# Exps ahead of the turned copies on ScalarE, and scores ahead of the last weights on VectorE, in a decoder's attention stage

## The chip, the cores and the metric

One Trainium2 chip, one core of it. The metric is the device time of one launch in microseconds (us), lower is better. Four engines compute side by side: TensorE (PE; its weight loads are PEld), VectorE (DVE), ScalarE (ACT) and GpSimd (POOL). Each runs its own list of instructions in order and meets the others at semaphores; SyncE (SP) issues most DMA transfers.

## The reference, cut to what matters

The program is one step of a hybrid decoder layer: two SwiGLU blocks, RWKV7 and mLSTM heads, sparse attention (NSA) and attention over memory tokens, for a prompt of 1024 tokens and 64 sample tokens, all in float32. The change touches only the part of NSA in which the prompt's queries look at selected key blocks and at a sliding window:

```python
def _nsa_win_attend(q, qpos, kv, kpos):
    s = jnp.einsum('btgrd,bsgd->btgrs', q, kv[:, :, 0]) * dh ** -0.5
    mask = (kpos[None, :] >= 0) & (d >= 0) & (d < NSA_WINDOW)
    p = _masked_softmax(s, mask[None, :, None, None, :])
    return jnp.einsum('btgrs,bsgd->btgrd', p, kv[:, :, 1])
...
gt = jax.nn.sigmoid(gates + gate_b)
o = gt[..., 0:1] * o_c + gt[..., 1:2] * o_s + gt[..., 2:3] * o_w
```

There are 8 query heads, as G = 2 key heads with R = 4 queries each. The selected branch is the same with another mask; `o_c` is the compressed branch, whose weights exist already when this stage begins.

## The kernel before, in words

The launch runs through stages that are separated by barriers of all engines: dense blocks first, then the two stages that prepare NSA, then the attention stage (`at_pe`, `at_act`, `at_dve`, `at_gp`, `at_sp`), then the memory attention and the second dense block. The attention stage begins and ends at a barrier.

It works through 16 groups, k = 0 to 15. An even k is the selected branch (br = 0) and an odd k the window branch (br = 1) of the same tile of 128 queries, i = k // 2. A group has n = z - a tiles of 128 keys: i + 1 for the selected branch (1 to 8), at most 5 for the window. So n runs 1, 1, 2, 2, 3, 3, 4, 4, 5, 5, 6, 5, 7, 5, 8, 5. The rows of scores lie in `SSEL` for even groups and in `SWIN` for odd ones.

The loop of all engines is over steps (k, j), j = 0 to 3 (`at_steps`), with k from -1. A step does two things at once: it makes the scores of head r = j of group k + 1, and it turns and uses a third of the key tiles of group k:

- TensorE: `scores(k + 1, j)` (L3406) into four PSUM banks. In step 0 the first key tile of group k is turned (`turn`, L3417: four transposes for each g, into a ring of two PSUM banks); it waits for `weights_ready`, that is for all eight rows of weights of group k. For even k the compressed branch follows (`compressed`, L3434). In steps 1 to 3, for each of its tiles s: `turn(k, s + 1)` if there is one, then `value(k, s)` (L3427), which waits for the copy of tile s. A turn waits until its bank of the ring of two is read.
- VectorE: `prepare(k + 1, j)` (L3492) scales and masks the scores and finds the maximum, then raises `scores_ready`. `finish` (L3505, L3507, L3511) waits for the exps and multiplies them by the gate over their sum; it raises `weights_ready`. In step 0, `finish(k, 3)` comes before `prepare(k + 1, 0)`; in steps 1 to 3, `finish(k + 1, j - 1)` comes after `prepare(k + 1, j)`. `store` moves a finished tile out.
- ScalarE: in each step the turned tiles are copied out of PSUM first (L3464, two copies of 128x512 for each tile, into four buffers `PTT`), then the two exps of (k + 1, j) run (L3471), which wait for `scores_ready`.
- GpSimd builds the selected branch's mask for the next query tile (L3385, L3388) as soon as `prepare` of the last head of the present one is done.

Below, n is the number of key tiles of the group that is turned (k), and n' that of the group that is scored (k + 1).

Of the kernel before, what the change touches and what calls it, by code (L numbers as in the profile page):

```python
# [11 lines left out]
ACT = mybir.ActivationFunctionType  # L12
AX = mybir.AxisListType

P = 128
# [131 lines left out]
def build(nc, I, O):  # L147

    ctx = ExitStack()
    with ctx:  # L150
# [3 lines left out]
        def sem(name):  # L154
            return ctx.enter_context(nc.semaphore(name))
# [37 lines left out]
        scores_ready, exps_done, weights_ready = sem("scores_ready"), sem("exps_done"), sem("weights_ready")  # L193
# [3144 lines left out]
        am = arena.take(P, 4, 2, 3)  # L3338

        GROUPS = [(br, i) for i in range(8) for br in range(2)]  # L3340

        def keys_of(k):
            br, i = GROUPS[k]
            return (0 if br == 0 else max(0, i - 4)), i + 1

        def rows_p(k, g, r):
            return (SSEL if GROUPS[k][0] == 0 else SWIN)[:, g, r]

        def tiles_at(k, j):
            a, z = keys_of(k)  # L3350
            n = z - a
            return [] if j == 0 else list(range(a + n * (j - 1) // 3, a + n * j // 3))

        def turns_at(k, j):

            if k < 0:
                return []
            a, z = keys_of(k)
            return [(k, s) for s in ([a] if j == 0 else [t + 1 for t in tiles_at(k, j) if t + 1 < z])]

        def turned_by(k):
            return sum(2 * (keys_of(q)[1] - keys_of(q)[0]) for q in range(k + 1))

        def at_steps():
            return [(k, j) for k in range(-1, len(GROUPS)) for j in range(4)]
# [88 lines left out]
        def at_act(act):  # L3454
            a_ = act.eng
            for k, j in at_steps():
                for q, s in turns_at(k, j):
                    for g in range(2):
                        act.wait_ge(turned_full, act.due(turned_full))
                        n = act.counts[turned_full.name] - 1  # L3460
                        b = act.nt.next()
                        if n >= 4:
                            act.wait_ge(values_done, n - 3)
                        a_.copy(PTT[:, n % 4], b).then_inc(turned_read, 1)  # L3464
                if k + 1 < len(GROUPS):
                    a, z = keys_of(k + 1)
                    w = am[:, (4 * k + 4 + j) % 4]
                    act.wait_ge(scores_ready, act.due(scores_ready))
                    for g in range(2):
                        s = rows_p(k + 1, g, j)[:, 0:(z - a) * P]  # L3470
                        a_.activation(s, s, ACT.Exp, bias=w[:, g, 0:1], scale=-1.0, accum_out=w[:, g, 1:2]).then_inc(exps_done, 1)  # L3471

        def at_dve(v):
            e = v.eng

            def prepare(k, r):
                br, i = GROUPS[k]
                a, z = keys_of(k)
                w = am[:, (4 * k + r) % 4]
                if br == 0 and r == 0:  # L3480
                    v.wait_ge(masks_ready, v.due(masks_ready))
                if r == 0 and k >= 2:
                    v.wait_ge(turned_full, turned_by(k - 2))
                for c in range(0, (z - a) * P, BANK):
                    n = min(BANK, (z - a) * P - c)
                    for g in range(2):
                        mask = SM[:, g, c:c + n] if br == 0 else WM[:, (4 - (i - a)) * P + c:(4 - (i - a)) * P + c + n]
                        v.wait_ge(scores_full, v.due(scores_full))
                        if c:
                            v.wait_ge(scores_read, v.ns.n - 1)  # L3490
                        b = v.ns.next()
                        e.tensor_tensor_reduce(out=rows_p(k, g, r)[:, c:c + n], in0=b[:, 0:n], in1=mask,  # L3492
                                               scale=nrq[:, i, r, g:g + 1], scalar=(3e38 if c == 0 else w[:, g, 0:1]),
                                               op0=ALU.add, op1=ALU.min, accum_out=w[:, g, 0:1]).then_inc(scores_read, 1)
                v.wait_ge(scores_read, v.counts[scores_full.name])
                v.eng.sem_inc(scores_ready, 1)  # L3496
                if br == 0 and r == 3:
                    v.eng.sem_inc(masks_used, 1)

            def finish(k, r):  # L3500
                br, i = GROUPS[k]
                a, z = keys_of(k)
                w = am[:, (4 * k + r) % 4]
                v.wait_ge(exps_done, v.due(exps_done, 2))
                e.reciprocal(w[:, :, 2:3], w[:, :, 1:2]).then_inc(vector_done, 1)  # L3505
                v.wait_ge(vector_done, v.done(vector_done))
                e.tensor_tensor(w[:, :, 2:3], w[:, :, 2:3], NG[:, i, 3 * r + 1 + br:24:12].unsqueeze(2), ALU.mult).then_inc(vector_done, 1)  # L3507
                v.wait_ge(vector_done, v.done(vector_done))
                for g in range(2):
                    s = rows_p(k, g, r)[:, 0:(z - a) * P]  # L3510
                    ins = e.tensor_scalar(s, s, w[:, g, 2:3], None, ALU.mult)  # L3511
                    ins.then_inc(weights_ready, 1)

            def store(k):
                br, i = GROUPS[k]
                v.wait_ge(values_done, turned_by(k))
                b = v.no.next()
                if i >= 2:
                    v.wait_ge(heads_stored[i % 2], v.due(heads_stored[i % 2], 32))
                e.tensor_copy(OB_P[:, i % 2], b.rearrange("p (r c) -> p r c", r=4)).then_inc(heads_read, 1)  # L3520
                v.wait_ge(heads_read, v.done(heads_read))
                v.eng.sem_inc(heads_out, 1)

            for k, j in at_steps():
                if j == 0 and k >= 0:
                    finish(k, 3)
                if k + 1 < len(GROUPS):
                    prepare(k + 1, j)
                    if j:
                        finish(k + 1, j - 1)  # L3530
                if j == 1 and k >= 1 and GROUPS[k - 1][0] == 1:
                    store(k - 1)
            store(len(GROUPS) - 1)
# [631 lines left out]
        def _(eng):  # L4165
# [16 lines left out]
            eng.sem_inc(stage_ends, 1)  # L4182
            eng.wait_ge(stage_ends, act.met())
            at_act(act)
            eng.sem_inc(stage_ends, 1)
            eng.wait_ge(stage_ends, act.met())
# [55 lines left out]
        def _(eng):  # L4242
# [16 lines left out]
            eng.sem_inc(stage_ends, 1)  # L4259
            eng.wait_ge(stage_ends, v.met())  # L4260
            at_dve(v)
            eng.sem_inc(stage_ends, 1)
            eng.wait_ge(stage_ends, v.met())
# [46 lines left out]
```

## Time and profile before

| what | value |
|---|---|
| device time, median of 3 runs | 3940.38 us (3935.20 to 3948.24) |
| profiled execution: its own time | 3940.38 us |
| profiled execution: span of the trace | 3938.6 us |
| PE busy in the span | 3572.8 us (91%) |
| DVE, ACT, POOL busy | 1293.4 us (33%), 562.5 us (14%), 182.0 us (5%) |
| attention stage | 2332.7 to 2600.9 us of the span |

The span is the time between the first and the last instruction of the trace. A busy share is an average over stages that have different limits; for a change in one stage its own stretch of the trace is what counts. In the timelines the first number is the start, the second the length, and the bracket at the end is the idle time of the engine just before, with what ended it.

### The profile page before, as it was taken

Reading aid. Unit: us, or ns where it says so; the run is one execution under the profiler, and the core shown is the slowest. Engines: PE = TensorE matmul, PEld = TensorE weight load, DVE = VectorE, ACT = ScalarE, POOL = GpSimd, SP = SyncE. Lnnn points to the kernel's source line nnn. Section 1 sums busy time; section 2 is a strip of 40 time slices with the busy share of each in tenths; the row PEclk is TensorE's granted clock in tenths of the full one; section 3 lists DMA queues with packets and bytes.
Section 4 is the critical chain, followed back from the end, with each engine's and each line's share of the span. In section 5 each row is a group of like instructions: output and inputs, shape, how many; then the busy total and the mean of one; then the engine's idle time right before and its main releaser. Section 6 shows DMA issues by size and latency. Waiting matters only on the chain. (4 is left out here: it accounts for less than half of the span.)

```text
span 3938.6 us, 44108 instructions
## 1 busy us (share of the span) xinstructions
PE 3572.8 (91%) x18084; PEld 2321.9 (59%) x18084; DVE 1293.4 (33%) x3068; ACT 562.5 (14%) x1259; POOL 182.0 (5%) x282
## 2 busy tenths in 40 slices
PE   7999889999999999995989368978799999999998
PEld 4666565666567777673666154444556556656776
DVE  3444513223303323224544257733342123111111
ACT  1000011000011100002223126620111001000000
POOL 3111110000000000000011010000000000000000
PEclk8999999999899999996789659988999999999999
DMA  6565553232334332335334410050042333233443
GB/s 158 177 186 172 161 148 98 73 88 61 92 110 123 91 98 72 105 113 115 63 126 161 76 73 11 6 169 16 1 118 70 107 102 102 68 98 102 131 126 94
DMA packets 601301, 399.64 MB, mean 101 GB/s; under 512 B 90332, under 2 KB 578125, under 8 KB 596621
## 3 DMA queue, kind: packets, MB, share of 16 engines
q1 hardware_dynamic: 573020, 312.00, 29.0%
q0 software_dynamic: 13824, 67.12, 5.2%
q10 hardware_dynamic: 14256, 17.71, 1.3%
q8 instruction: 144, 2.36, 0.3%
q14 instruction: 57, 0.46, 0.0%
HBM read 364.80 MB, written 36.13 MB: 102 GB/s over the span
## 5 line engine op out<-in xcount | busy, mean ns | idle before, releaser
L400 PE MATMUL psum<-arena 128*128 128x384 f32 (+1 forms) x4224 | 1337.1, 474 | 25.8 <-DVE arena L535 15.9
L400 PEld LDWEIGHTS psum<-arena 128*128 128x128 f32 x4224 | 800.0, 192 | 493.6 <-issue 31.7
L410 PE MATMUL psum<-arena 128*128 128x384 f32 (+1 forms) x2112 | 660.7, 472 | 0.0
L410 PEld LDWEIGHTS psum<-arena 128*128 128x128 f32 x2112 | 399.4, 191 | 234.5 <-issue 3.8
L433 PE MATMUL psum<-arena 128*128 128x384 f32 (+3 forms) x816 | 272.8, 491 | 0.0
L549 DVE SCALAR_TENSOR_TENSOR arena<-arena,psum 128x384 f32<-128x384 f32 (+1 forms) x132 | 70.2, 532 | 581.7 <-ACT arena L487 581.5
L487 ACT ACTIVATE arena<-psum 128x384 f32<-128x384 f32 (+1 forms) x132 | 62.4, 473 | 1356.9 <-PE psum L400 1356.9
L565 DVE SCALAR_TENSOR_TENSOR arena<-psum,arena 128x384 f32<-128x384 f32 (+1 forms) x96 | 51.4, 536 | 505.1 <-PE psum L410 505.1
L433 PEld LDWEIGHTS psum<-arena 128*128 128x128 f32 (+1 forms) x816 | 153.8, 193 | 97.0 <-issue 21.2
L558 DVE TENSOR_TENSOR arena<-psum,arena 128x384 f32<-128x384 f32 (+1 forms) x132 | 70.7, 535 | 422.9 <-PE psum L400 422.0
L442 PE MATMUL psum<-arena 128*128 128x264 f32 (+3 forms) x576 | 135.1, 396 | 0.0
L3619 PE MATMUL psum<-arena 128*128 128x384 f32 (+1 forms) x384 | 127.8, 494 | 0.0
L442 PEld LDWEIGHTS psum<-arena 128*128 128x128 f32 (+1 forms) x576 | 107.9, 189 | 24.2 <-issue 2.8
L3492 DVE CUSTOM_DVE_ANT_0 arena<-psum,arena 128x512 f32<-128x512 f32 (+3 forms) x192 | 105.8, 601 | 44.5 <-PE psum L3406 41.0
L3417 PE MATMUL psum<-arena 128*128 128x128 f32 x528 | 77.8, 294 | 37.6 <-DVE arena L3511 37.3
L3619 PEld LDWEIGHTS psum<-arena 128*128 128x128 f32 x384 | 77.2, 203 | 49.4 <-issue 10.6
L3417 PEld LDWEIGHTS psum<-arena 128*128 128x128 f32 x528 | 60.9, 148 | 71.3 <-DVE arena L3511 45.0
L3471 ACT ACTIVATE arena<-arena 128x640 f32<-128x640 f32 (+7 forms) x128 | 93.2, 731 | 30.9 <-DVEq L3496 30.7
L467 ACT COPY arena<-psum 128x384 f32<-128x384 f32 (+6 forms) x87 | 37.0, 425 | 421.9 <-PE psum L433 280.2
L1370 PEld LDWEIGHTS psum<-arena 64*64 64x64 f32 x1832 | 65.5, 142 | 47.0 <-issue 28.3
L1370 PE MATMUL psum<-arena 64*64 64x64 f32 x1832 | 77.2, 231 | 16.5 <-DVEq L1225 15.8
L3406 PE MATMUL psum<-arena 64*128 64x512 f32 (+3 forms) x384 | 80.7, 513 | 8.9 <-DVEq L4259 7.3
(560 smaller groups left out, 3283.5 us busy)
## 6 DMA issues: line engine op xcount, KB each, us to landing
arena<-in_ffa_up SPq DMA_DIRECT2D x132, 512.0 KB, 5.3
arena<-in_ffb_up SPq DMA_DIRECT2D x132, 512.0 KB, 5.2
arena<-in_ffa_down SPq DMA_DIRECT2D x48, 704.0 KB, 4.7
arena<-in_ffb_down SPq DMA_DIRECT2D x48, 704.0 KB, 4.6
arena<-in_w_in SPq DMA_DIRECT2D x27, 1024.0 KB, 5.9
arena<-in_w_in SPq DMA_DIRECT2D x9, 1056.0 KB, 6.0
pT<-arena ACTq DMA_DIRECT2D x32, 192.0 KB, 5.2
arena<-xs SPq DMA_DIRECT2D x2, 2176.0 KB, 15.4
```

The costliest lines, as they stand in the source:

```text
L400: ins = mm(b[:, 0:n], w[:, g, k], hC[:, k, 0:n], start=(k == 0), stop=(k == KD - 1))
L410: ins = mm(b[:, 0:n], w[:, k], actT[:, k, 0:n], start=(k == 0), stop=(k == FH - 1))
L433: ins = mm(b[0:m, 0:n], w, hC[:, k, 0:n], start=(k == 0), stop=(k == KD - 1))
L442: ins = mm(b[0:m, 0:width_o], hC[:, k, r0 - c0:r0 - c0 + m], w[:, k], start=(k == 0), stop=(k == KD - 1))
L549: v.eng.scalar_tensor_tensor(out=sg[:, f % 2, 0:n], in0=sg[:, f % 2, 0:n], scalar=1.0, in1=g[:, 0:n], op0=ALU.add, op1=ALU.mult).then_inc( ...
L558: v.eng.tensor_tensor(actT[:, f % FH, 0:n], u[:, 0:n], sg[:, f % 2, 0:n], ALU.mult).then_inc(up_read, 1)
L1370: ins = mm(b[p, h * 64:(h + 1) * 64], lhs[p, h], rhs[p, h], start=True, stop=True, skip_group_check=True)
L3406: mm(b[:, 0:n], NQ[p, r, i * P:(i + 1) * P], KT_P[p, br, c:c + n], start=True, stop=True).then_inc(scores_full, 1)
L3417: ins = pe.eng.transpose(b[:, r * P:(r + 1) * P], rows_p(k, g, r)[:, (s - a) * P:(s - a + 1) * P], ident)
L3471: a_.activation(s, s, ACT.Exp, bias=w[:, g, 0:1], scale=-1.0, accum_out=w[:, g, 1:2]).then_inc(exps_done, 1)
L3492: e.tensor_tensor_reduce(out=rows_p(k, g, r)[:, c:c + n], in0=b[:, 0:n], in1=mask, scale=nrq[:, i, r, g:g + 1], scalar=(3e38 if c == 0 els ...
L3619: ins = pe.eng.matmul(b[:, 0:n], wo[:, k, d * P:(d + 1) * P], MX[c][:, k], start=(k == 0), stop=(k == KD - 1))
```

## The change

On ScalarE, in each step the two exps of the group that is scored come before the copies of the turned tiles, where they came after them. On VectorE, in step 0 `prepare(k + 1, 0)` comes before `finish(k, 3)`, where it came after it. The number and the form of the instructions are the same; `turns_at` is written out where it was called. In step 0 of the last group, where there is nothing more to prepare, VectorE's order stays.

```diff
--- before.py
+++ after.py
@@ -3351,13 +3351,6 @@
             n = z - a
             return [] if j == 0 else list(range(a + n * (j - 1) // 3, a + n * j // 3))
 
-        def turns_at(k, j):
-
-            if k < 0:
-                return []
-            a, z = keys_of(k)
-            return [(k, s) for s in ([a] if j == 0 else [t + 1 for t in tiles_at(k, j) if t + 1 < z])]
-
         def turned_by(k):
             return sum(2 * (keys_of(q)[1] - keys_of(q)[0]) for q in range(k + 1))
 
@@ -3454,7 +3447,17 @@
         def at_act(act):
             a_ = act.eng
             for k, j in at_steps():
-                for q, s in turns_at(k, j):
+                if k + 1 < len(GROUPS):
+                    a, z = keys_of(k + 1)
+                    w = am[:, (4 * k + 4 + j) % 4]
+                    act.wait_ge(scores_ready, act.due(scores_ready))
+                    for g in range(2):
+                        s = rows_p(k + 1, g, j)[:, 0:(z - a) * P]
+                        a_.activation(s, s, ACT.Exp, bias=w[:, g, 0:1], scale=-1.0, accum_out=w[:, g, 1:2]).then_inc(exps_done, 1)
+                if k < 0:
+                    continue
+                a, z = keys_of(k)
+                for s in ([a] if j == 0 else [s + 1 for s in tiles_at(k, j) if s + 1 < z]):
                     for g in range(2):
                         act.wait_ge(turned_full, act.due(turned_full))
                         n = act.counts[turned_full.name] - 1
@@ -3462,13 +3465,6 @@
                         if n >= 4:
                             act.wait_ge(values_done, n - 3)
                         a_.copy(PTT[:, n % 4], b).then_inc(turned_read, 1)
-                if k + 1 < len(GROUPS):
-                    a, z = keys_of(k + 1)
-                    w = am[:, (4 * k + 4 + j) % 4]
-                    act.wait_ge(scores_ready, act.due(scores_ready))
-                    for g in range(2):
-                        s = rows_p(k + 1, g, j)[:, 0:(z - a) * P]
-                        a_.activation(s, s, ACT.Exp, bias=w[:, g, 0:1], scale=-1.0, accum_out=w[:, g, 1:2]).then_inc(exps_done, 1)
 
         def at_dve(v):
             e = v.eng
@@ -3522,12 +3518,10 @@
                 v.eng.sem_inc(heads_out, 1)
 
             for k, j in at_steps():
-                if j == 0 and k >= 0:
-                    finish(k, 3)
                 if k + 1 < len(GROUPS):
                     prepare(k + 1, j)
-                    if j:
-                        finish(k + 1, j - 1)
+                if (k, j) != (-1, 0) and (k + 1 < len(GROUPS) or j == 0):
+                    finish(k if j == 0 else k + 1, (j - 1) % 4)
                 if j == 1 and k >= 1 and GROUPS[k - 1][0] == 1:
                     store(k - 1)
             store(len(GROUPS) - 1)
```

## Rows read from the trace of the kernel before

**Rows 1.** First line of the page: span and instructions.

```profile
span 3938.6 us, 44108 instructions
```

**Rows 2.** Busy time by stretch: the attention stage, then after one long wait of TensorE.

```profile
2332.60:2600.10 267.50, 228.28 (x1240) 126.99 (x1240) 195.15 (x647) 166.41 (x388) 17.06 (x24) 0.93 0.03 8
...
2415.10:2418.50 3.40, 3.36 (x16) 3.30 (x16) 1.32 (x4) 1.94 (x5) 0.00 (x0) 0.53 0.02 5
```

**Rows 3.** Who waited for whom in the attention stage: us, times, longest.

```profile
PE psum L3417 <- DVE arena L3511: 37.3, 15, 4.4
...
DVE arena L3505 <- ACT arena L3471: 5.1, 7, 1.9
```

**Rows 4.** Timeline, k = 10: steps 2 and 3, then step 0 of k = 11.

```profile
2491.67 1.35 PE L3406 MATMUL psum<-arena 64*128 64x512 f32 x8
...
2492.95 1.09 PE L3417 MATMUL psum<-arena 128*128 128x128 f32 x8
...
2493.64 1.07 ACT L3464 COPY arena<-psum 128x512 f32<-128x512 f32 x2 [0.62 <-PE psum L3417]
...
2494.98 1.09 PE L3417 MATMUL psum<-arena 128*128 128x128 f32 x8
...
2496.01 1.08 PE L3427 MATMUL psum<-arena 128*64 128x512 f32 x4
...
2496.64 0.84 ACT L3471 ACTIVATE arena<-arena 128x640 f32<-128x640 f32 x1
...
2497.01 1.35 PE L3406 MATMUL psum<-arena 64*128 64x512 f32 x8
...
2498.18 0.75 DVE L3492 CUSTOM_DVE_ANT_0 arena<-psum,arena 128x512 f32<-128x512 f32 x1 [1.69 <-PE psum L3406]
...
2500.36 0.83 ACT L3471 ACTIVATE arena<-arena 128x640 f32<-128x640 f32 x1 [0.30 <-DVEq L3496]
...
2501.19 1.77 PE L3406 MATMUL psum<-arena 64*128 64x512 f32 x8
...
2502.13 0.17 DVE L3505 RECIPROCAL arena<-arena 128x2 f32<-128x2 f32 x1 [0.29 <-ACT arena L3471]
...
2503.60 1.09 PE L3417 MATMUL psum<-arena 128*128 128x128 f32 x8 [0.64 <-DVE arena L3511]
```

**Rows 5.** Groups by line and shape, attention stage: exps of 640 and 1024 keys.

```profile
L3471 ACT ACTIVATE arena<-arena 128x640 f32<-128x640 f32 x40 | 32.9, 827 | 2.6 <-DVEq L3496 2.6
...
L3471 ACT ACTIVATE arena<-arena 128x1024 f32<-128x1024 f32 x8 | 9.1, 1145 | 1.5 <-DVEq L3496 1.5
```

**Rows 6.** Timeline, k = 13: steps 2 and 3, with eight key tiles scored.

```profile
2552.44 1.99 PE L3406 MATMUL psum<-arena 64*128 64x512 f32 x8
...
2558.43 1.99 PE L3406 MATMUL psum<-arena 64*128 64x512 f32 x8
...
2559.59 0.75 DVE L3492 CUSTOM_DVE_ANT_0 arena<-psum,arena 128x512 f32<-128x512 f32 x1 [0.48 <-PE psum L3406]
...
2562.57 1.15 ACT L3471 ACTIVATE arena<-arena 128x1024 f32<-128x1024 f32 x1 [0.46 <-DVEq L3496]
...
2563.23 1.35 PE L3406 MATMUL psum<-arena 64*128 64x512 f32 x8
```

**Rows 7.** Timeline: first turns of groups after TensorE waited for the weights.

```profile
2415.14 1.97 PE L3417 MATMUL psum<-arena 128*128 128x128 f32 x8 [3.49 <-DVE arena L3511]
...
2428.70 1.35 PE L3406 MATMUL psum<-arena 64*128 64x512 f32 x8
...
2430.55 1.09 PE L3417 MATMUL psum<-arena 128*128 128x128 f32 x8 [0.50 <-DVE arena L3511]
...
2482.81 1.68 PE L3417 MATMUL psum<-arena 128*128 128x128 f32 x8 [2.84 <-DVE arena L3511]
...
2566.85 1.09 PE L3417 MATMUL psum<-arena 128*128 128x128 f32 x8 [2.26 <-DVE arena L3511]
...
2589.69 1.09 PE L3417 MATMUL psum<-arena 128*128 128x128 f32 x8 [1.93 <-DVE arena L3511]
```

## The prediction

> **What bounds the kernel now.** I read the first line of the page for the span [rows 1], then the busy time of the attention stage by itself, since both edits lie in it. The stage takes 267.5 us, TensorE is busy for 228.3 of them, VectorE for 195.2, ScalarE for 166.4, at a granted clock of 0.93 [rows 2]. So TensorE is the bound, but only just: 39 us of it are idle. The table of waits says where: TensorE's turns waited 37.3 us in 15 pieces for VectorE's last weights (L3511), nearly all of the idle time; VectorE in turn waited only 5.1 us for exps [rows 3]. Between those pieces TensorE has no gap. The timeline of a step shows this: scores at 2491.67, turn at 2492.95, value, turn at 2494.98, value at 2496.01, the next scores at 2497.01 [rows 4]. That is 5.34 us, all TensorE. The reader is to see in the same rows what makes it possible: the copies of the first turned tile start at 2493.64, 0.69 us after the turn began, while the exps of this step start only at 2496.64. The copies feed TensorE at once; the exps are needed by VectorE much later.
>
> **The copies behind the exps.** No instruction is added or removed; the cost is in the order. After the change a step's copies wait until its exps are done. For n' = 5 I take from [rows 4]: the first score reaches VectorE 1.17 us after TensorE starts it (2497.01 to 2498.18); from there to the start of the exps is 2.18 (to 2500.36); the two exps are 2 x 0.83 = 1.65 [rows 5]. So the exps end R = 5.0 us after the start of the scores. The turn ring has two banks, so the second turn of a step can't begin before the first copy, about 0.6 later (a pair of copies is 1.07), and at that point TensorE has long done its first turn and value: it stops at 1.3 + 1.0 + 1.0 = 3.3 and stands until 5.6. From there a turn whose second half waits for the second copy, and a value, put the next scores at R + 2.7 = 7.7 in place of 5.34: +2.35. In the last step of a group with one turn and two values, the second value waits for this step's copies: R + 1.6 = 6.6 in place of the 4.18 from 2497.01 to 2501.19, +2.45. In the last step of the longest groups (two turns, three values) it is R + 3.6 = 8.6 in place of 6.2. So about +2.4 in each step of these kinds for n' = 5.
>
> For n' = 8 the masks take 2.98 (2559.59 to 2562.57) [rows 6] and the exps 2 x 1.145 = 2.3 [rows 5], so R = 6.4; the steps go from 5.99 (2552.44 to 2558.43) and 4.80 (to 2563.23) [rows 6] to 9.1 and 8.0, +3.15 each. n' = 6 and 7 lie between, and I interpolate +2.65 and +2.9. For n' = 4 with one pair of score chunks I estimate R = 4.1 and +1.75.
>
> The steps in which a turn or value needs a copy of the same step are those with two or more tiles: one for each k = 6 and 7, two for each n = 5 (k = 8, 9, 11, 13), three each for k = 10, 12, 14. By n': 12 steps at n' = 5, two each at 6, 7 and 8, one at 4. Sum: 12 x 2.4 + 2 x 2.65 + 2 x 2.9 + 2 x 3.15 + 1.75 = 47.9 us. Steps with one tile have the copy of the step before, which now ends later; I estimate +2.6 in all for k = 4 to 7, less 1.8 for score banks that are read earlier after a window group. Net +1.
>
> **The last weights behind the next scores.** In step 0 VectorE did `finish(k, 3)` at once, when the exps were there, and TensorE's first turn of the group waits for just that. Now it first does `prepare(k + 1, 0)`, which in the long groups must wait for scores that TensorE has only started. So the turn comes 1.17 + the masks + the finish after the scores: with n' = 7 and n = 5 that is 1.17 + 2.7 + 1.47 (from 2502.13 to 2503.60) = 5.35 us, where it was 2.41 (2501.19 to 2503.60) [rows 4]. Over the eight boundaries k = 7 to 14 the same sum gives 40.6 us, where scores to turn took 25.1 (the first of them 1.85, from 2428.70 to 2430.55, the last 3.62, from 2563.23 to 2566.85 [rows 6, 7]): +15.5. In k = 0 to 6 VectorE is already behind, and the turn is put off by one `prepare`, at most 2 x 0.75 = 1.5 (the 512-key operation is 0.75 [rows 4]), on the mean some 1.05: +7.4, less part of the 5.1 us in which VectorE waited for exps [rows 3], so +6.5. What the edits win: the exps of (k, 3) no longer stand behind copies, and GpSimd's mask building no longer slows a finish that TensorE waits for (that is in the 25.1 against 40.6). And in k = 15, where VectorE's order stays, the last weights are ready before TensorE's last value, so its wait of 1.93 goes [rows 7]: -1.9. VectorE and ScalarE have the room: a step of 7.7 us holds 3.6 us of VectorE's and 2.7 of ScalarE's work.
>
> **TensorE's clock.** The trace shows what a long wait does. After a wait of 3.49 us the eight transposes took 1.97 us, after 2.26 us 1.09; after 2.84 us they took 1.68 [rows 7]. In the stretch behind the first of these the granted clock is 0.53, near the lower of the two levels (1.2 GHz), over 3.4 us [rows 2]. After the change the wait before the first turn is 3.3 to 4.2 us in all long groups, where six of them (k = 7, 8, 9, 11, 13, 14) kept the full clock: 0.88 for the turn and as much for what follows, 1.75 x 6 = 10.5. Within steps the new gap is 2.3 us at n' = 5, about like the 2.26 that kept the clock, and 2.7 to 3.1 in the six steps of n' = 6 to 8: I take half of them at the low level, a turn and a value longer by 1.8, so 5.4. Together +16; the bounds are 0 and what all steps at the low level would cost (below).
>
> The Trainium skill ("TensorE: Matmul & The Clock Gate", the section on HAM oscillation) says that a kernel whose array waits between every burst of matmuls is throttled again at each wait and so starts each burst cold. By that rule the gap inside every one of the 19 steps would cost too; the sum by it is that of the second rival. The short gaps of this trace don't bear it out, the long ones do.
>
> **The sum.** 47.9 + 1 + 15.5 + 6.5 - 1.9 = 69, and 16 for the clock: 85 us. The profiled execution's own time, 3940.4 us (its span of 3938.6 and 1.8 around it), is also the median of the runs. The stage ends at a barrier and what follows issues its loads behind it, so nothing later hides or repeats the shift: 3940.4 + 85 = 4025 us, 2.2% slower. Without the clock's part it is 4009.
>
> **Rivals.**
>
> 1. Faster: the exps' early end is worth more than the late copies. It would need TensorE's stall at the boundaries, 37.3 us [rows 3], to vanish while the ring of two banks doesn't stop it: 3940 - 37 = 3903 us. It decides from the point at which scores, masks and exps together end before the second turn is due, R + 0.6 below 3.3 us. For it speaks that this stall is the only large one; against it that R is 5.0 and that VectorE waited for exps for 5.1 us only. Chance 0.04.
> 2. Slower still: the clock falls in every step. A turn and a value at the low level cost 1.8 more in 19 steps, 34 in place of 5, and scores at the low level feed VectorE later, some 0.7 x 19 = 13: 4025 + 29 + 13 = 4067. Against it stands the 2.26 us wait at full clock [rows 7]; for it that the waits would now come one behind another. Chance 0.16.
> 3. The stalls in the steps overlap with those at the boundaries: VectorE and ScalarE have caught up by the time of step 0, so less is left to wait there than I add, and only half of the sum of 69 shows, with no cost of the clock: 3975. Against it, the new waits at step 0 start from the scores of that step and not from what is late. Chance 0.09.
> 4. Nothing: what the edits win and lose comes out within 0.3% (12 us, about what a measurement of this kernel can tell from no change). For it nothing but an unseen slack in the copies speaks. Chance 0.02.
>
> **How the numbers follow.** The forecast, 0.69, has its own range of 3995 to 4050. Its lower end leaves out the clock and a fifth of the rest, its upper end has the clock fall in all long gaps and in some of the short ones. The range to hold 8 times in 10 takes in most of rival 2 too and ends at 4068; its lower end, 3985, leaves out rivals 1 and 4, most of rival 3 and little else. Slower by over 0.3%: 0.69 + 0.16 + 0.09 = 0.94, same 0.02, faster 0.04.
>
> **What would show it.** In the profile after: exps (L3471) directly behind `scores_ready`, and copies (L3464) behind them; in the waits a new entry of TensorE's turns for the copies of ScalarE, some 40 us, that was near zero; scores to scores 7.7 us where it was 5.34; the turn's wait for L3511 up from 37.3 us to about 50 to 60; the wait at the last group gone; the stage some 350 us long, with a granted clock below 0.93. I am wrong if the turns' wait for copies is small (the steps), if the wait for L3511 falls (the boundaries), or if the eight transposes take 1.97 us inside steps of n' = 5 (the clock).

## The result, and the profile after

The changed kernel takes 4049.25 us (median of 4 runs, 4044.0 to 4055.69), the kernel before 3944.31 us beside it (3935.2 to 3948.24). The ratio is 1.027, with a 95% interval of 1.0244 to 1.0297: 105 us slower, where I had forecast 85 us slower (4025 us, range 3985 to 4068). The profiled execution took 4047.8 us.

First the page, its span and its busy times:

```profile
span 4046.1 us, 44108 instructions
...
PE 3607.0 (89%) x18084; PEld 2331.8 (58%) x18084; DVE 1295.5 (32%) x3068; ACT 563.9 (14%) x1259; POOL 182.2 (5%) x282
```

TensorE's busy time is 34 us higher than the 3572.8 us of before, with the same 18084 instructions. So part of the loss is waiting and part is the same matmuls running longer. The attention stage alone, from the first scores to the last store (in the columns of [rows 2]; measured to the same point, the stage before is 268.2 us with the same 228.3 us of TensorE):

```profile
2330.70:2708.90 378.20, 269.03 (x1240) 141.06 (x1240) 197.24 (x648) 167.38 (x388) 17.11 (x24) 0.83 0.02 6
```

The stage has grown by 110.0 us, which is the whole loss; the rest of the launch did not get longer. TensorE's busy time in it went up by 40.7 us (228.3 to 269.0), its idle time by 69.3 (39.9 to 109.2), and the granted clock down from 0.93 to 0.83. This split is the main reading of this case. The waits of the stage, to be read against [rows 3]:

```profile
PE psum L3410 <- DVE arena L3507: 54.6, 15, 5.5
...
PE psum L3410 <- ACT arena L3467: 32.6, 21, 2.6
...
PE psum L3420 <- ACT arena L3467: 19.6, 11, 3.0
...
DVE arena L3501 <- ACT arena L3456: 0.5, 2, 0.3
```

The wait for the last weights went from 37.3 to 54.6 us, and 52.2 us (32.6 + 19.6) of waits for ScalarE's copies are new: together +69.5, the idle time that was added. VectorE hardly waits for exps any more (5.1 to 0.5 us); that is what the change wins, and nothing is gained by it on the path.

The steps of k = 10 again, steps 2 and 3 and then step 0 of k = 11, against [rows 4]:

```profile
2543.01 1.35 PE L3399 MATMUL psum<-arena 64*128 64x512 f32 x8
...
2544.17 0.75 DVE L3488 CUSTOM_DVE_ANT_0 arena<-psum,arena 128x512 f32<-128x512 f32 x1 [3.42 <-PE psum L3399]
...
2546.35 0.83 ACT L3456 ACTIVATE arena<-arena 128x640 f32<-128x640 f32 x1 [3.66 <-DVEq L3492]
...
2547.99 1.05 ACT L3467 COPY arena<-psum 128x512 f32<-128x512 f32 x2
...
2548.61 1.17 PE L3410 MATMUL psum<-arena 128*128 128x128 f32 x8 [2.22 <-ACT arena L3467]
...
2549.71 1.97 PE L3420 MATMUL psum<-arena 128*64 128x512 f32 x4
...
2551.61 2.02 PE L3399 MATMUL psum<-arena 64*128 64x512 f32 x8
...
2557.89 1.56 PE L3420 MATMUL psum<-arena 128*64 128x512 f32 x4 [2.23 <-ACT arena L3467]
...
2559.38 1.77 PE L3399 MATMUL psum<-arena 64*128 64x512 f32 x8
...
2564.92 1.97 PE L3410 MATMUL psum<-arena 128*128 128x128 f32 x8 [3.77 <-DVE arena L3507]
```

The masks begin 1.16 us after the scores, the exps at 2546.35, the copies behind them at 2547.99 and TensorE's second turn at 2548.61, 5.60 us after the scores, after 2.22 us of idleness. The value that follows takes 1.97 us where a value took 1.08. From scores to scores it is 8.60 and 7.77 us, where it was 5.34 and 4.18; the boundary is 5.54 (2559.38 to 2564.92) where it was 2.41.

The values at 2549.71 and 2557.89 are both longer than 1.08 us, for two different reasons. The last three numbers of these rows are the granted clock, the DMA share and GB/s:

```profile
2549.70:2551.60 1.90, 1.90 (x5) 0.30 (x4) 0.00 (x0) 0.70 (x2) 0.00 (x0) 0.50 0.00 0
...
2557.85:2559.35 1.50, 1.46 (x4) 0.38 (x4) 0.00 (x0) 0.47 (x1) 0.00 (x0) 1.00 0.00 0
```

The first runs at half the clock. The second runs at the full clock, and its 1.56 us are 0.48 more because its second half waits for the second of the two copies; the profile counts that as busy. With eight key tiles scored [rows 6]:

```profile
2637.84 1.99 PE L3399 MATMUL psum<-arena 64*128 64x512 f32 x8
...
2645.67 1.97 PE L3410 MATMUL psum<-arena 128*128 128x128 f32 x8 [2.62 <-ACT arena L3467]
...
2649.06 1.99 PE L3399 MATMUL psum<-arena 64*128 64x512 f32 x8
...
2656.10 2.45 PE L3420 MATMUL psum<-arena 128*64 128x512 f32 x4 [3.02 <-ACT arena L3467]
...
2658.48 2.50 PE L3399 MATMUL psum<-arena 64*128 64x512 f32 x8
```

Here the steps are 11.22 and 9.42 us, where they were 5.99 and 4.80 and I had forecast 9.1 and 8.0, and the turn takes 1.97 us. At the last group the wait of 1.93 [rows 7] is gone; the turn follows the value before it at once:

```profile
2697.66 1.09 PE L3410 MATMUL psum<-arena 128*128 128x128 f32 x8
```

By line, the same matmuls before and after (scores, turns, values; us busy, mean ns of one):

```profile
L3406 PE MATMUL psum<-arena 64*128 64x512 f32 (+3 forms) x384 | 80.7, 513 | 8.9 <-DVEq L4259 7.3 <-DVE arena L3492 1.4
...
L3417 PE MATMUL psum<-arena 128*128 128x128 f32 x528 | 77.8, 294 | 37.6 <-DVE arena L3511 37.3 <-ACT arena L3464 0.2
...
L3427 PE MATMUL psum<-arena 128*64 128x512 f32 x264 | 69.2, 614 | 0.0
```

```profile
L3399 PE MATMUL psum<-arena 64*128 64x512 f32 (+3 forms) x384 | 94.7, 607 | 8.7 <-DVEq L4253 7.3 <-DVE arena L3488 1.4
...
L3410 PE MATMUL psum<-arena 128*128 128x128 f32 x528 | 86.8, 317 | 87.4 <-DVE arena L3507 54.6 <-ACT arena L3467 32.6
...
L3420 PE MATMUL psum<-arena 128*64 128x512 f32 x264 | 83.2, 672 | 19.6 <-ACT arena L3467 19.6
```

Scores took 14.0 us more in all, turns 9.0, values 14.0, with no instruction added. Not all of this is the clock: 11 values wait for a copy (the 19.6 us above), and in each the wait for the second copy adds 0.48 us that is counted as busy, some 5 us of the 14.0. An estimate from these rows is thus 35 us of low clock in the 40.7.

Where it was lost, from the first turn of k = 7 to that of k = 15, before and after:

```profile
2430.55:2589.69 159.14, 144.67 (x820) 79.21 (x820) 126.04 (x388) 106.68 (x218) 8.31 (x9) 0.98 0.03 8
```

```profile
2447.38:2697.66 250.28, 178.63 (x820) 91.57 (x821) 125.06 (x380) 105.73 (x216) 8.33 (x9) 0.83 0.02 5
```

Busy time rose by 34.0 us in these eight groups and by 6.8 in the small ones (k = 0 to 6). Of the 34.0, 10.1 lie directly behind the wait for the last weights: from each group's first turn to its second, TensorE takes 38.9 us in all, where it took 28.8. The other 23.9 lie in the steps, with the scores of step 0.

### The profile page after: what moved, and what is told of

It reads as the page before. It is cut to its first block and busy times, and to the rows that moved or that the text cites. A ratio compares the mean times of both kernels' runs of the same rounds, so it can differ in the third digit from the quotient of the medians.

```text
span 4046.1 us, 44108 instructions
## 1 busy us (share of the span) xinstructions
PE 3607.0 (89%) x18084; PEld 2331.8 (58%) x18084; DVE 1295.5 (32%) x3068; ACT 563.9 (14%) x1259; POOL 182.2 (5%) x282
## 5 line engine op out<-in xcount | busy, mean ns | idle before, releaser
L3410 PE MATMUL psum<-arena 128*128 128x128 f32 x528 | 86.8, 317 | 87.4 <-DVE arena L3507 54.6
L3613 PEld LDWEIGHTS psum<-arena 128*128 128x128 f32 x384 | 77.1, 202 | 49.2 <-issue 10.1
L3399 PE MATMUL psum<-arena 64*128 64x512 f32 (+3 forms) x384 | 94.7, 607 | 8.7 <-DVEq L4253 7.3
L3420 PE MATMUL psum<-arena 128*64 128x512 f32 x264 | 83.2, 672 | 19.6 <-ACT arena L3467 19.6
## 6 DMA issues: line engine op xcount, KB each, us to landing
arena<-xs SPq DMA_DIRECT2D x2, 2176.0 KB, 15.4
```

The costliest lines, as they stand in the source:

```text
L3399: mm(b[:, 0:n], NQ[p, r, i * P:(i + 1) * P], KT_P[p, br, c:c + n], start=True, stop=True).then_inc(scores_full, 1)
L3410: ins = pe.eng.transpose(b[:, r * P:(r + 1) * P], rows_p(k, g, r)[:, (s - a) * P:(s - a + 1) * P], ident)
L3420: mm(o[64 * g:64 * g + 64], NR[:, s, c + 64 * g:c + 64 * g + 64], PTT[:, n % 4], start=False, stop=(br == 1 and s == z - 1), skip_group_ch ...
L3613: ins = pe.eng.matmul(b[:, 0:n], wo[:, k, d * P:(d + 1) * P], MX[c][:, k], start=(k == 0), stop=(k == KD - 1))
```

## The experiments

The chip's runs of one kernel scatter by some 0.3%, so beside each ratio I give the length of the attention stage in the profile, from the first scores to the last store. It is 268.2 us before and 378.2 after. It comes from one execution each; in every run below the stage's change against the kernel before lies inside the interval of the ratio, times 3940 us. Differences between two changed kernels rest on the stage lengths, unless the intervals are apart.

### ScalarE's order alone

```diff
 kernel before, at_act:
                 for k, j in at_steps():
+                if k + 1 < len(GROUPS):
...
+                    act.wait_ge(scores_ready, act.due(scores_ready))
...
+                        a_.activation(s, s, ACT.Exp, bias=w[:, g, 0:1], scale=-1.0, accum_out=w[:, g, 1:2]).then_inc(exps_done, 1)
...
                         a_.copy(PTT[:, n % 4], b).then_inc(turned_read, 1)
-                if k + 1 < len(GROUPS):
...
-                    act.wait_ge(scores_ready, act.due(scores_ready))
...
-                        a_.activation(s, s, ACT.Exp, bias=w[:, g, 0:1], scale=-1.0, accum_out=w[:, g, 1:2]).then_inc(exps_done, 1)
```

> The kernel before with ScalarE's order of the changed one (exps first) and VectorE's order as it was. My theory: the late copies stop TensorE inside 19 steps (waits of turns and values for the copies, near zero before, about 50 us), but the wait for the last weights falls in the long groups, since exps (k, 3) are done before step 0 begins and finish(k, 3) follows at once; the granted clock falls in the steps. Worked out: +49 for the steps, -15 for the boundaries, +15 to +20 for the clock, so +50 us, between 40 and 60. Rival: only the two orders together do harm, and exps first alone is free or a gain: 0 to -30 us. Rival: all of the change's cost is here: +105.

Measured: ratio 1.0132 (1.0092 to 1.0172), that is +52 us; the stage 327.4 us, +59.2. Waits and stage:

```profile
PE psum L3417 <- ACT arena L3474: 40.5, 26, 3.0
...
PE psum L3427 <- ACT arena L3474: 19.4, 11, 3.0
...
PE psum L3417 <- DVE arena L3514: 13.9, 6, 4.4
```

```profile
2325.70:2653.10 327.40, 251.11 (x1240) 126.74 (x1240) 197.03 (x648) 163.95 (x388) 17.08 (x24) 0.89 0.03 6
```

The waits for copies are there in full (59.9 us, where I had 49). The wait for the last weights fell from 37.3 to 13.9, by 23.4 where I had 15. Idle time rose by 36.4 us (39.9 to 76.3), where my 49 - 15 gives 34: both terms were too small and nearly cancel. Busy time rose by 22.8, where I had 15 to 20 for the clock. The rivals fall: the order does harm alone, and it does not carry the whole cost.

### VectorE's order alone

```diff
 kernel before, at_dve:
             for k, j in at_steps():
-                if j == 0 and k >= 0:
-                    finish(k, 3)
                 if k + 1 < len(GROUPS):
                     prepare(k + 1, j)
-                    if j:
-                        finish(k + 1, j - 1)
+                if (k, j) != (-1, 0) and (k + 1 < len(GROUPS) or j == 0):
+                    finish(k if j == 0 else k + 1, (j - 1) % 4)
```

> The kernel before with VectorE's order of the changed one (prepare of the next group ahead of the last finish) and ScalarE's order as it was. My theory: no wait for copies inside the steps; the wait of the first turn for the last weights grows by some 20 us in all, and after it the transposes run at the lower clock: +32 us, between 25 and 40. Together with the run of ScalarE's order alone this would be less than the 105 of both. Rival: VectorE was behind at these points anyway and the swap alone costs nothing: 0 to +5.

Measured: ratio 1.0125 (1.0076 to 1.0173), +49 us; the stage 310.1 us, +41.9. Both are above the 40 us that I had as the upper end, though the interval of the ratio (30 to 68 us) takes it in.

```profile
PE psum L3417 <- DVE arena L3511: 64.1, 16, 5.6
```

```profile
2345.30:2655.40 310.10, 243.68 (x1240) 134.70 (x1240) 196.69 (x648) 167.14 (x388) 17.04 (x24) 0.85 0.03 7
```

No wait for copies appears, and the one for the last weights is up by 26.8 us (I had 20). Busy time is up by 15.4. The two orders alone sum to 101.1 us of the stage's 110.0: nearly additive, each does harm by itself, and I had expected less from the sum (50 + 32) than it gave. One turn of this run needs care in reading:

```profile
2588.55 1.99 PE L3406 MATMUL psum<-arena 64*128 64x512 f32 x8
...
2594.36 1.09 PE L3417 MATMUL psum<-arena 128*128 128x128 f32 x8 [3.82 <-DVE arena L3511]
```

```profile
2595.38:2598.65 3.27, 3.27 (x10) 1.00 (x9) 1.43 (x4) 3.01 (x6) 0.00 (x0) 0.58 0.00 0
```

After 3.82 us of idleness this turn still ran at the full clock, but the scores right behind it had a granted clock of 0.58. So the first matmuls behind a wait do not show by themselves what the wait cost. Nor does the length of the last wait tell it: in this run the matmuls behind a wait of 3.11 us (2419.77) all ran at the full clock, while with ScalarE's order alone the value at 2474.01, behind a turn that had waited 1.81 us, ran at 0.50.

### TensorE kept busy in the waits of the changed kernel

```diff
 changed kernel, at_pe:
+            def fill(n):
+                pe.wait_ge(scores_read, pe.ns.freed())
+                c = pe.ns.first + pe.ns.n % pe.ns.banks
+                for x in range(n):
+                    pe.eng.transpose(psum[:, c * BANK + x % 4 * P:c * BANK + (x % 4 + 1) * P], ones, ident)
...
                     value(k, s, o)
+                    if k >= 6 and k < 15 and j and s == tiles_at(k, j)[0] and len(tiles_at(k, j)) > 1:
+                        fill(16)
```

> The changed kernel with 16 transposes of a constant into the next free score bank after the first value of each step with two or more tiles (k = 6 to 14), where TensorE otherwise waits for ScalarE; some 2 us of extra TensorE work per step that nothing reads, 19 times. Nothing of the result changes. My theory, that the waits inside steps lower the clock and that this is the part of the cost I undersized: 15 to 25 us faster than the changed kernel, at 4025 to 4035 us, ratio to the kernel before about 1.022, with a granted clock near 1 in these steps and second turns and values at 1.1 us. Rival: the clock costs nothing on the path there and the excess is longer waits: same as the changed kernel (4049) or slower.

Measured: 4030.77 us, ratio 1.0234 (1.0196 to 1.0272), an interval that overlaps that of the changed kernel (from 1.0244); the stage 361.0 us, 17.2 less than the changed kernel:

```profile
2321.60:2682.60 361.00, 286.80 (x1544) 165.13 (x1544) 197.34 (x648) 166.60 (x388) 17.09 (x24) 0.90 0.02 6
```

In the steps of k = 10 to 12 the turns behind these waits take 1.14 us and the values 1.08, at the full clock, as expected; the mean of a value is 617 ns. A value of a last step still takes 1.56 us, which is the wait for its second copy.

The second run puts filler into the boundaries too:

```diff
                 if j == 0:
+                    if 0 < k < 15:
+                        fill(26)
                     turn(k, a)
```

> As the kernel with transposes in the steps, and 26 more of them (some 3.3 us) between the scores of step 0 and the first turn of each group k = 1 to 14. My theory: with the clock held up in both kinds of waits the turns and what follows run at full clock also at the boundaries, 14 x 1.7 = 24 us less: about 4005 to 4015 us, close to the 4009 that the waits alone give; the stage's idle time in TensorE plus filler stays what it was. Rival: the filler itself comes in the way at small groups and gives the gain back: 4030 or more.

Measured: 4007.96 us, ratio 1.0174 (1.0135 to 1.0212), clear of the changed kernel's; the stage 339.9 us, 38.3 less than the changed kernel, with filler, turns and values at these means:

```profile
L3434 PE MATMUL psum<-arena 128*128 128x128 f32 x668 | 80.2, 276 | 6.2 <-DVE arena L3498 6.1
...
L3410 PE MATMUL psum<-arena 128*128 128x128 f32 x528 | 73.9, 284 | 19.8 <-ACT arena L3477 11.3 <-DVE arena L3517 8.1
...
L3420 PE MATMUL psum<-arena 128*64 128x512 f32 x264 | 76.2, 623 | 7.9 <-ACT arena L3477 7.8
```

```profile
2327.00:2666.90 339.90, 303.59 (x1908) 188.49 (x1908) 197.31 (x648) 165.63 (x388) 17.09 (x24) 0.97 0.03 6
```

More work for TensorE, 668 transposes that nobody reads, makes the changed kernel faster. The granted clock is 0.97, the mean of a value 623 ns where it was 672, of a transpose 284 where it was 317. Without the filler TensorE is busy for 223.4 us (303.6 - 80.2), 45.6 less than in the changed kernel; idle time and filler together are 116.5 us, 7.3 more than the 109.2 there (TensorE waits for the score bank for 6.1 us ahead of the filler). So the low clock did cost time on the path: filler in the steps gave 17 us back and filler at the boundaries 21 more, and 38 us is less than the clock took, as the filler costs something too. Not all of it was lost by the change: 223.4 us is 4.9 less than the 228.3 of the kernel before, whose long waits lower the clock as well. For the same reason it is partly chance that what is left over the kernel before, 339.9 - 268.2 = 71.7 us, is close to the 69 us that the prediction had for the waits alone.

### A third order on ScalarE

```diff
 kernel before, at_act:
+            def copies(turns):
+                for q, s in turns:
...
             for k, j in at_steps():
-                for q, s in turns_at(k, j):
...
+                turns = turns_at(k, j)
+                copies(turns[:1])
                 if k + 1 < len(GROUPS):
...
                         a_.activation(s, s, ACT.Exp, bias=w[:, g, 0:1], scale=-1.0, accum_out=w[:, g, 1:2]).then_inc(exps_done, 1)
+                copies(turns[1:])
```

> The kernel before with a third order on ScalarE: copies of the step's first turned tile, then the exps, then the other copies. My theory says it is the step's first copies behind the exps that hurt, not earlier exps: no waits for copies beyond a few us, exps up to 1.6 us earlier in steps with two turns, so the same time as before or up to 5 us faster. Rival: any copy behind exps stops TensorE: +15 us or more, from the third tile's turn on.

Measured: ratio 1.0007 (0.9988 to 1.0026), no difference; the stage 271.0 us, 2.8 more.

```profile
2342.60:2613.60 271.00, 233.57 (x1240) 128.89 (x1240) 195.97 (x648) 166.37 (x388) 17.04 (x24) 0.91 0.03 8
```

TensorE's turns and values wait for copies for 1.0 us in all (four times), though exps now stand ahead of the second turn's copies in each step with two turns. In this kernel it is the first copies of a step that must not stand behind the exps. Its idle time is 37.4 us, 2.5 less than before; its busy time is 5.3 more, at a clock of 0.91. I can't say whether that is more than the scatter of one profile.

### GpSimd's mask later

```diff
 kernel before, prepare:
-                if br == 0 and r == 3:
-                    v.eng.sem_inc(masks_used, 1)
 at_dve:
                 if j == 0 and k >= 0:
                     finish(k, 3)
+                    if GROUPS[k][0] == 0:
+                        v.eng.sem_inc(masks_used, 1)
```

> The kernel before with one signal moved: GpSimd may build the next mask only after finish(k, 3) of the selected group, not after prepare(k, 3). It tests my reading that GpSimd's mask building slows the two finishes that TensorE waits for (tensor_scalar pairs of 2.35 us in place of 1.15). My theory: those pairs fall back to 1.15, the first turn of the window groups comes 1.5 us earlier seven times, and four or five of them keep the full clock: 10 to 17 us faster, 3927 to 3934. Rival: the slow-down only moves to the prepare that follows, or the finishes are slow for another reason: no difference beyond 3 us.

Measured: ratio 0.9985 (0.9964 to 1.0007), not told apart from no change; the stage 262.3 us, 5.9 less, and in it the turns' wait for the last weights 32.0 us, 5.3 less.

```profile
2334.20:2596.50 262.30, 227.86 (x1240) 124.81 (x1240) 190.62 (x648) 166.78 (x388) 18.91 (x24) 0.93 0.03 8
```

```profile
2475.80 1.15 DVE L3509 TENSOR_SCALAR arena<-arena 128x768 f32<-128x768 f32 x2
...
2477.72 1.82 DVE L3509 TENSOR_SCALAR arena<-arena 128x768 f32<-128x768 f32 x2
...
2477.81 2.52 POOL L3385 COPY arena<-arena 128x896 f32<-128x896 f32 x2 [32.28 <-DVEq L3526]
...
2479.59 1.09 PE L3417 MATMUL psum<-arena 128*128 128x128 f32 x8 [2.14 <-DVE arena L3509]
```

The same place before the move: GpSimd's copy starts 0.98 us ahead of VectorE's first pair of multiplications.

```profile
2477.97 1.92 POOL L3385 COPY arena<-arena 128x896 f32<-128x896 f32 x2 [33.11 <-DVEq L3498]
...
2478.95 2.35 DVE L3511 TENSOR_SCALAR arena<-arena 128x768 f32<-128x768 f32 x2
```

The first pair of multiplications (128x768) is back at 1.15 us from 2.35, but the second, which took 1.15 before, takes 1.82: the signal stands behind this pair in VectorE's list, and yet GpSimd's copy begins at 2477.81, 0.09 us after the pair began, so it still falls on it. GpSimd's two copies take 2.52 us where they took 1.92. The gain is less than the 10 to 17 us that I had expected, in the direction of my reading: the slowed pair moved along with GpSimd's copy, so part of the cost only moved. The turns that come earlier are those of the selected groups, whose weights these pairs make; I had written window groups.

With 8 transposes of filler ahead of the first turns as well:

> The kernel with the late mask signal, and 8 transposes of a constant (about 1 us) ahead of the first turn of each group, so that the clock holds in what is left of these waits. Theory: a few us better than the late signal alone if waits of 2.3 to 3 us still lower the clock (up to 1.7 us for each of some five groups), 3920 to 3930. Rival: the waits are short enough by then and the filler delays turns in the groups that do not wait: 0 to +5 against the late signal.

Measured: ratio 0.9996 (0.9976 to 1.0016); the stage 273.2 us, 10.9 more than with the late signal alone. The device times of the two kernels, 3935.35 and 3937.82 us, do not show these 10.9 us, and their intervals overlap; they rest on one profile of each. In that profile the rival was right in kind. TensorE now waits 18.4 us for a free score bank before it may begin the filler (L3441):

```profile
PE psum L3441 <- DVE arena L3500: 18.4, 11, 3.3
```

The filler itself takes 17.1 us. The other matmuls gain 7.0 us by it (220.9 us busy without the filler, from 227.9), idle time and filler lose 17.9. So filler helped where the waits were sure and long, and shows no gain where they weren't.

### The compressed branch ahead of the first turn

```diff
 kernel before, at_pe:
                 if j == 0:
-                    turn(k, a)
                     if br == 0:
                         o = compressed(i)
+                    turn(k, a)
```

> The kernel before with the compressed branch's four matmuls ahead of the first turn of the selected groups, not behind it: TensorE does 1.06 us of work (1.9 at the low clock) that waits for nothing while it waits for the last weights of the group. It tests that TensorE is idle there and only there, and that a shorter wait keeps its clock. My theory: seven or eight waits shorter by 1.0 to 1.9 us each and the turns behind them at 1.1 us more often: the stage 8 to 15 us shorter, 3928 to 3935. Rival: the next scores, which then follow the turn at once, only wait for VectorE in its place: the stage within 3 us.

> The same with the late mask signal of the earlier run. If both gains are of different waits (GpSimd's slow-down of VectorE's finishes, TensorE's order) they add: the stage 13 to 20 us shorter than before, 3920 to 3928. If the late signal already took the wait that the compressed branch fills, no more than the better of the two.

Measured: alone 3932.18 us, ratio 0.9971 (0.9953 to 0.9989), the stage 259.0 us, 9.2 less. With the late mask signal 3923.68 us beside 3940.53 us, ratio 0.995 (0.9931 to 0.9969), the stage 251.4 us:

```profile
PE psum L3417 <- DVE arena L3509: 21.0, 15, 3.0
```

```profile
2328.30:2579.70 251.40, 227.92 (x1240) 124.03 (x1240) 190.50 (x648) 165.61 (x388) 18.93 (x24) 0.94 0.03 8
```

The stage's gains of 5.9 and 9.2 us add up to 15.1, and 16.8 was measured together. The wait for the last weights is 21.0 us, from 37.3. Both runs came out inside what was expected. This version is faster than both kernels: useful work in place of filler in a wait that is there anyway.

## Why the prediction was right, and where it missed

- **The copies behind the exps: right, one piece missing.** The exps end R = 5.0 us after the scores and the second turn begins 5.6 after them, I wrote; the trace has 4.98 (the copies' start) and 5.60. I had 48.9 us of idle time for the steps in all; 52.0 us of waits for copies were added, on 0.2 before (now 32.6 us of turns, where I had named some 40, and 19.6 us of values). For the last step I let a value run 1.0 us once it could start (R + 1.6), but its second half waits for the second copy: 1.56 us, 0.48 more in each of 11 values, of which the sum has nothing. I also had no wait in the steps of k = 2 and 3, where it is 3.2 us.
- **The last weights behind the next scores: right in kind, mixed in size.** For k = 11 I had 5.35 us from scores to turn, and it is 5.54. Over the eight boundaries k = 7 to 14 it is 46.4 us (4.88 the first, 6.33 the last) where I had 40.6. Most of the missing 5.8 is in the boundaries k = 8, 9, 10, 12 and 14, whose scores run at the low clock in whole or in part: for k = 14 the first mask begins 2.22 us after the scores (2658.48 to 2660.70), not 1.17. I had given that to the second rival only. The waits themselves rose by 16.2 us there (I had 15.5), and in k = 0 to 6 by 3.0, where I had 6.5. The total wait of 54.6 us lies in my 50 to 60. The wait at the last group is gone, as forecast.
- **The sum of the waits: right, with some luck.** 69 forecast, 69.3 measured as added idle time of TensorE. It is 52.0 + 16.2 + 3.0 - 1.9, where I had 48.9 + 15.5 + 6.5 - 1.9: 3.8 us too little and 3.5 too much cancel.
- **TensorE's clock: the step that missed.** I had 16 us, 10.5 at the boundaries and 5.4 in half of the steps with n' = 6 to 8; busy time went up by 40.7 us, some 35 of them by the clock. The boundaries of k = 7 to 14 were right (10.1 us). The mis-sized terms are the steps, 23.9 us where I had 5.4 (some 3 of these are the second copies), and the small groups, 6.8 us where I had none (some 2 of them second copies). The first comes from taking "a gap of 2.3 us at n' = 5" for free, because one wait of 2.26 us before had kept the clock; the same trace has a wait of 2.65 us, which the prediction passed over, with eight transposes of 1.97 us behind it (2374.29). Of the 11 waits of 2.0 to 2.3 us in the steps of k = 8 to 14, 5 are followed by matmuls at the low clock within the same step and 6 are not; all 5 of 2.4 to 3.1 us are. One of the 11 is the sign that I had named for being wrong, eight transposes of 1.9 us inside a step of n' = 5:

```profile
2484.61 1.90 PE L3410 MATMUL psum<-arena 128*128 128x128 f32 x8 [2.30 <-ACT arena L3467]
```

The filler runs show that the low clock costs time and doesn't only lengthen busy time: 17 us back in the steps and 21 at the boundaries. The Trainium skill ("TensorE: Matmul & The Clock Gate", the section on HAM oscillation) describes a kernel whose array waits between its bursts of matmuls and is throttled again at every one of these waits. That kernel's waits are longer than nearly all gaps inside the steps here, which my prediction did not say when it applied the rule to all 19 steps. The trace agrees in part: many steps of the changed kernel have matmuls at the low clock, but not all, and the 4049 us lie between my forecast and the 4067 of the second rival.
- **Rivals.** The faster one (3903) falls: VectorE's wait for exps was the 5.1 us that it could win. Half the sum (3975) falls with the measured 69.3. The second, the clock in every step, had the nearer mechanism for the excess; 4049 is about 24 above my forecast and 18 below it.
- **Not settled.** What decides whether a given short wait lowers the clock: of waits of the same 2.22 us some did and some didn't. And how much of the small excess of VectorE's order alone (41.9 against at most 40) is the clock and how much its longer waits; I made no run with filler in it.

## What to carry to other kernels

An engine that serves two others should serve first the one that waits at once. The copies fed TensorE within a microsecond, the exps were needed much later, so exps first turned a step of 5.3 us, all of it TensorE's work, into a chain of scores, masks, exps and copies of 7.7 us at the full clock (2543.01 to 2551.61 is 8.60, of which the value at the low clock is 0.89). When the bound engine is TensorE, count every wait that recurs in a loop twice: once as idle time, and once for the matmuls that follow at the lower clock, here some 35 us on top of 69. And where TensorE must wait for something, look for its own work that waits for nothing and put it there (the compressed branch: 9 us of the stage for one call moved).

## What the runs showed of the hardware

- 668 transposes of a constant, 80 us of extra TensorE work, took 38 us off the stage, at a granted clock of 0.97 in place of 0.83.
- A wait can lower the clock later than the first matmuls behind it: after 3.82 us the turn ran at 1.00 and the scores behind it at 0.58 (VectorE's order alone). And waits of about the same length do not always do it: of 11 waits of 2.0 to 2.3 us in the changed kernel, 5 were followed by the low clock.
- VectorE's multiplications of 128x768 beside a copy of GpSimd take 1.82 or 2.35 us a pair, without one 1.15; GpSimd's copies beside them took 1.92 or 2.52. A signal that stands behind such a pair in VectorE's list reached GpSimd 0.09 us after the pair began.
